# A split between two halves of the second rows, a reordered attention and a shared last norm

## What was changed

At three boundaries (ahead of both second FFNs, and ahead of the shared K/V with the next FFN) the low part of one weight unit is made between the two halves' sums and turns, and SyncE writes and reads one half before the other. At the K/V one, the second half's gain of the next norm stands behind the K/V's low part. In layer 0's attention, `values(1, 0)` stands ahead of the first turn, the last `values` between the two halves of a projection pass, and VectorE's last `combine` ahead of a split. At the end, the mean square's sum goes from GpSimd to VectorE, and the two halves of the last rows are scaled one by VectorE, one by ScalarE, which issues its own store.

```diff
-                o_transposes(0, 0)
                 values(1, 0)
+                o_transposes(0, 0)
...
-                wo(3, 0)
+                wo(3, 0, 0)
                 values(1, 3)
+                wo(3, 0, 1)
                 wo(0, 1)
...
             def x_moved(name):
...
+                in_turn = name in ("ln_ffn2_0", "kv_norm", "ln_ffn2_1")
+                if not in_turn:
+                    out(0)
+                    out(1)
                 for j in range(2):
+                    if in_turn:
+                        out(j)
                     sp.wait_ge(s_x_bounced[j], 16 * (m + 1))
...
-            def residual_turned(key, scale, u_last):
+            def residual_turned(key, scale, u_last, u_between=None):
...
+                    if j == 0 and u_between is not None:
+                        split(u_between)
...
-                            x_gained(name, 1, "kv_norm")
+                            x_gained(name, 1, "kv_norm", halves=(0,))
                             x_lo("kv_norm", 1)
+                            x_gained(name, 1, "kv_norm", halves=(1,))
...
-                residual_turned(("wo", layer), 1.0, u0 - 1)
-                split(u0 + 2)
+                residual_turned(("wo", layer), 1.0, u0 - 1, u0 + 2)
                 split(u0 + 3)
...
+            combine(1, 3)
             split(U_WO_A + 3)
-            combine(1, 3)
...
-            residual_turned(("down", 1), 0.5, U_KV - 1)
-            split(U_FFN1_1 + 1)
+            residual_turned(("down", 1), 0.5, U_KV - 1, U_FFN1_1 + 1)
...
+            pool.wait_ge(s_part_ss, 3)
             nc.gpsimd.tensor_tensor(rstd[:, 1:2], ms[:, 1:2], mhalf[:, 0:1], ALU.pow).then_inc(s_rstd, 1)
...
+            act.wait_ge(s_last_gained, 1)
+            act.wait_ge(s_rstd, rstd_count("final_norm", 1))
+            nc.scalar.activation(xn[:, 1, 0:BANK], xn[:, 1, 0:BANK], ACT.Copy, scale=rstd[:, 1:2]).then_inc(s_last, 1)
+            act.wait_ge(s_last, 1)
+            act.dma_start(out[0, own(1), 0:BANK], xn[:, 1, 0:BANK]).then_inc(s_out, 16)
...
+                if j == 0:
+                    dve.wait_ge(s_res, 1)
+                    nc.vector.tensor_tensor(xn[:, 1, cols], x[:, 1, cols], vec[:, v, cols],
+                                            ALU.mult).then_inc(s_last_gained, 1)
+            dve.wait_ge(s_part_ss, 2)
+            nc.vector.tensor_scalar(ms[:, 1:2], ss_part[:, 0:1], ss_part[:, 1:2], EPS, ALU.add,
+                                    ALU.add).then_inc(s_part_ss, 1)
             dve.wait_ge(s_rstd, rstd_count("final_norm", 1))
-            for j in range(2):
-                cols = slice(BANK * j, BANK * (j + 1))
-                nc.vector.scalar_tensor_tensor(out=xn[:, 1, cols], in0=x[:, 1, cols], scalar=rstd[:, 1:2],
-                                               in1=vec[:, v, cols], op0=ALU.mult, op1=ALU.mult).then_inc(s_xn, 1)
+            nc.vector.scalar_tensor_tensor(out=xn[:, 1, BANK:D], in0=x[:, 1, BANK:D], scalar=rstd[:, 1:2],
+                                           in1=vec[:, v, BANK:D], op0=ALU.mult, op1=ALU.mult).then_inc(s_xn, 1)
```

More of the change, by code:

```diff
@@ L291, in trunk @@
         s_out = sem("s_out")
+        s_part_ss = sem("s_part_ss")
+        s_last_gained = sem("s_last_gained")
+        s_last = sem("s_last")
         block = ctx.enter_context(nc.Block())
@@ L715, in wo @@
                     projected(0, U_WO_A, i, pos, part)
+                values(1, 0)
                 o_transposes(0, 0)
-                values(1, 0)
                 scores(0, 1, 2)
@@ L922, in x_moved, with out @@
                 m = MOVES.index(name)
-                for j in range(2):
+                def out(j):
                     sp.wait_ge(s_x_turned, 2 * m + j + 1)
                     sp.dma_start(x_bounce[j], x_turned[j]).then_inc(s_x_bounced[j], 16)
+                in_turn = name in ("ln_ffn2_0", "kv_norm", "ln_ffn2_1")
+                if not in_turn:
+                    out(0)
+                    out(1)
                 for j in range(2):
+                    if in_turn:
+                        out(j)
                     sp.wait_ge(s_x_bounced[j], 16 * (m + 1))
@@ L1047, in _ @@
             sp.dma_start(out[0, own(0), :], xn[:, 0, :]).then_inc(s_out, 16)
-            for j in range(2):
-                cols = slice(BANK * j, BANK * (j + 1))
-                sp.wait_ge(s_xn, 2 + j)
-                sp.dma_start(out[0, own(1), cols], xn[:, 1, cols]).then_inc(s_out, 16)
+            sp.wait_ge(s_xn, 2)
+            sp.dma_start(out[0, own(1), BANK:D], xn[:, 1, BANK:D]).then_inc(s_out, 16)
             sp.wait_ge(s_out, 16 * 3)
@@ L1582, in _ @@
                 act.wait_ge(s_res, j + 1)
-                nc.scalar.activation(junk[:, cols], x[:, 1, cols], ACT.Square,
-                                     accum_out=ss_part[:, j:j + 1]).then_inc(s_ss, 1)
+                nc.scalar.activation(junk[:, cols], x[:, 1, cols], ACT.Square, scale=1.0 / 32.0,
+                                     accum_out=ss_part[:, j:j + 1]).then_inc(s_part_ss, 1)
+            act.wait_ge(s_last_gained, 1)
[3 more added lines that the diff above has]
+            act.dma_start(out[0, own(1), 0:BANK], xn[:, 1, 0:BANK]).then_inc(s_out, 16)
         @block.vector
@@ L1608, in lo_part, with x_gained @@
                 nc.vector.tensor_tensor(dst, src, hi.bitcast(F32), ALU.subtract).then_inc(s_read[b], 1)
-            def x_gained(name, pos, key, last=True):
-                for j in range(2):
+            def x_gained(name, pos, key, last=True, halves=(0, 1)):
+                for j in halves:
                     y, gain = y_of(name, pos, j), gain_of(name, j)
```

## The computation

```python
for layer in range(DEPTH):
    h = h + 0.5 * swiglu(rms_norm(h, ln_ffn1[layer]), ffn1_w_gate[layer], ffn1_w_up[layer], ffn1_w_down[layer])
    u = rms_norm(h, ln_mix[layer])
    if layer < N_A_LAYERS:
        h = h + diff_attention(u, ...)
    else:
        h = h + swa_sink_attention(u, ..., k_band, v_band, cos, sin)
    h = h + 0.5 * swiglu(rms_norm(h, ln_ffn2[layer]), ffn2_w_gate[layer], ffn2_w_up[layer], ffn2_w_down[layer])
    if layer == N_A_LAYERS - 1:
        k_band, v_band = shared_kv(h, kv_norm, ...)
return rms_norm(h, final_norm)
```

## Where the time went without the edit

| | |
|---|---|
| time, median of 3 | 933.71 us (932.9 to 933.96) |
| profiled execution: its time / its span | 932.57 / 930.2 us |
| granted clock of TensorE | 0.999 |
| busy: PE / DVE / ACT / POOL | 917.6 (99%) / 566.5 (61%) / 461.5 (50%) / 97.2 (10%) us |
| share of the chain that ended last: PE / DVE / ACT | 91% / 7% / 1% |
| `x_bounce` write of a half, 256 KB, issue to landing | 2.0 us (median) |
| `xn<-x_bounce` read of a quarter of a half, 64 KB, issue to landing | 2.0 us (median) |

### One profiled run, no edit

The page is one execution under the profiler, slowest core; times in us unless marked ns, Lnnn a source line. Parts: engine busy times, 40 slices in busy tenths (PEclk is TensorE's granted clock), DMA queues, the critical chain, the costliest instruction groups (busy, mean ns, idle before and its releaser), DMA issues.

```text
span 930.2 us, 11508 instructions
## 1 busy us (share of the span) xinstructions
PE 917.6 (99%) x4267; PEld 752.1 (81%) x4267; DVE 566.5 (61%) x568; ACT 461.5 (50%) x581; POOL 97.2 (10%) x174
## 2 busy tenths in 40 slices
PE   8999999999999999999999999999999999999997
PEld 7888888888877788888888888888876778888885
DVE  5566663564586766665467666654578676765542
ACT  6354643455685545544344454534458555444431
POOL 1650000034311100000004000000040010000000
PEclk9999999999999999999999999999999999999999
DMA  9798776556432688877557778884472188887621
GB/s 317 194 324 254 249 243 221 181 181 226 181 93 89 198 267 261 251 259 232 178 184 237 227 238 254 292 264 162 156 269 94 46 260 255 270 249 282 228 82 46
DMA packets 162235, 197.60 MB, mean 212 GB/s; under 512 B 14296, under 2 KB 133152, under 8 KB 162192
## 3 DMA queue, kind: packets, MB, share of 16 engines
q1 hardware_dynamic: 161664, 196.65, 65.0%
q0 software_dynamic: 512, 0.36, 0.5%
q10 hardware_dynamic: 16, 0.00, 0.0%
HBM read 181.77 MB, written 15.20 MB: 212 GB/s over the span
## 4 chain that ended last, share of the span: by engine, by line
PE 91%; DVE 7%; ACT 1%; issue 0%; POOL 0%; POOLq 0%; DVEq 0%; ACTq 0%
PE bank L450 58%; PE bank L487 18%; PE bank L491 9%; DVE w_lo L1602 3%; PE bank L507 2%; PE bank L641 1%; PE bank L694 1%; DVE xn L1626 1%; PE bank L634 0%; DVE xT_lo L1638 0%; DVE x L1645 0%; PE bank L616 0%; PE bank L672 0%; PE bank L468 0%; DVE shared L1827 0%
## 5 line engine op out<-in xcount | busy, mean ns | idle before, releaser
L1602 DVE TENSOR_TENSOR w_lo<-raw,w_hi 128x2048 fp32r<-128x2048 f32 x154 | 351.6, 2293 | 182.5 <-ACT w_hi L1240 182.1
L1240 ACT ACTIVATE w_hi<-raw 128x2048 fp32r<-128x2048 f32 x154 | 294.6, 1917 | 187.7 <-PE bank L491 100.2
L450 PE MATMUL bank<-w_hi,xT_hi 128*128 128x512 f32 x832 | 326.1, 392 | 2.5 <-DVE w_lo L1909 1.1
L450 PE MATMUL bank<-w_hi,xT_lo 128*128 128x512 f32 x832 | 324.1, 390 | 0.0
L450 PE MATMUL bank<-w_lo,xT_hi 128*128 128x512 f32 x832 | 324.0, 389 | 0.0
L450 PEld LDWEIGHTS bank<-w_hi,xT_hi 128*128 128x128 f32 x832 | 156.2, 188 | 37.9 <-issue 2.2
L450 PEld LDWEIGHTS bank<-w_hi,xT_lo 128*128 128x128 f32 x832 | 156.2, 188 | 32.7
L450 PEld LDWEIGHTS bank<-w_lo,xT_hi 128*128 128x128 f32 x832 | 156.3, 188 | 31.5
L487 PE MATMUL bank<-w_hi,hT_hi 128*128 128x512 f32 x348 | 135.8, 390 | 0.0
L487 PE MATMUL bank<-w_lo,hT_hi 128*128 128x512 f32 x348 | 135.4, 389 | 0.0
L491 PE MATMUL bank<-w_hi,hT_lo 128*128 128x512 f32 x348 | 107.1, 389 | 0.0
(11 more groups left out here) (174 smaller groups left out, 566.5 us busy)
## 6 DMA issues: line engine op xcount, KB each, us to landing
raw<-in_ffn_w_down SPq DMA_DIRECT2D x88, 512.0 KB, 5.5
raw<-in_ffn_w_gate SPq DMA_DIRECT2D x86, 512.0 KB, 5.9
raw<-in_ffn_w_up SPq DMA_DIRECT2D x86, 512.0 KB, 7.0
raw<-in_a_w_qkv SPq DMA_DIRECT2D x24, 512.0 KB, 5.4
h_bounce<-silu SPq DMA_DIRECT2D x40, 256.0 KB, 6.6
xn<-h_bounce SPq DMA_DIRECT2D x160, 64.0 KB, 3.3
raw<-in_a_w_o SPq DMA_DIRECT2D x8, 512.0 KB, 3.8
raw<-in_b_w_q SPq DMA_DIRECT2D x8, 512.0 KB, 5.8
```

The costliest lines, as they stand in the source:

```text
L450: mm = nc.tensor.matmul(bank[b][:, :], xs[:, kt, own(pos)], ws[:, slot(u), cols], start=(kt == 0 and i == 0), stop=(kt == KT - 1 and i == 2))
L1240: nc.scalar.activation(w_parts(u)[0], raw[:, slot(u), :], ACT.Copy).then_inc(s_hi, 1)
L1602: nc.vector.tensor_tensor(lo, raw[:, slot(u), :], hi.bitcast(F32), ALU.subtract).then_inc(s_lo, 1)
```

## Forecast, written ahead of the run

TensorE, busy 99% of the span, was taken to bound the kernel, so only waits and tail count. Terms -0.9 - 0.7 - 0.8 + 2 x 1.7 = +1.0 us gave 934.5 us, within 931.0 to 936.3.

## Timing with the edit

Run time stayed within half a per cent, up by 0.32%.

The changed kernel took 936.31 us (median of 16, 935.13 to 939.16), the kernel before 933.58 us beside it (16, 932.68 to 936.03). The ratio is 1.0032 with a 95% interval of 1.0024 to 1.0039: slower by about 2.7 us, the way that was forecast, but by more than the forecast 934.5 us, and 0.01 us above the range that was given. Of the three outcomes that were given chances, it is the one with 0.25, slower by over 0.2%.

What follows compares the result with a forecast made beforehand.

Steps and rivals of the forecast that it cites:

- the one with 0.25: Whole kernel: slower by over 0.2%, chance 0.25; faster by over 0.2% had 0.20, within 0.2% had 0.55.
- The second half reaches VectorE near 317.3, the second rows are ready near 318.7: Ahead of second FFN: half turned at 311.5 not 309.2, landing about 317.3 not 315.36; second rows ready near 318.7.
- TensorE is later by 1.7 us at each of the two boundaries, the saved wait counted in: Ahead of both second FFNs: TensorE would have come to the second rows at 317.07; they are ready near 318.7.
- Attention gives 0.9 us: Attention: half an output-projection pass behind the last values removes the wait for the second output's eviction, 0.9 us with restart.
- the wait of 0.4 us for the last combine: Attention: the earlier combine only trades this 0.4 us wait for one on the unit's split behind it.
- The boundary at the shared K/V gives 0.7 us: Shared K/V boundary: earlier split and halved gains take most of the 0.6 us wait, 0.7 with the small gap before.
- The end gives 0.8 us: Tail: two multiplies of 1.41 us run side by side and one GpSimd step goes, about 0.8 us.
- the sum of +1.0 us: Whole kernel: -0.9 attention, -0.7 K/V boundary, -0.8 tail, + 2 x 1.7 at the FFN boundaries.
- The strongest way to the other side: FFN boundaries: shorter issues and landings spare TensorE the wait; each gives back about 0.5 us, time about 930.4 us.

Runs made afterwards that it cites:

- the first four experiments: Changed kernel with one edit each: two FFN boundaries undone, 931.79 us; first half's low part earlier, 932.15; both writes ahead of reads, 936.94; nine unused matmuls, 936.65.
- the last two: Changed kernel with eight unused matmuls ahead of the second rows at both FFN boundaries, 935.74 us; the changed kernel once more, 937.06 us.

## Looking back

### Why the prediction was right in direction and too small

**The main cause: the second rows came late at both second FFNs, and TensorE lost time twice over it.** These are the second 128 rows of the kernel, which reach a stage in two halves of 512 columns. Ahead of both second FFNs the change has VectorE make one weight unit's low part (2.2 us) between the two halves' turns, so the second half was turned, written, read and gained 2 us later; VectorE's list had the second half's gain ahead of the first half's low part, so TensorE, which could have begun with the first half, waited 1.9 and 2.1 us. With those two boundaries put back alone the kernel took 931.79 us, 1.9 us less than the kernel before, where the whole change took 2.7 more: the two boundaries cost about 4.6 us. With only VectorE's order turned round there, first half's low part first, it took 932.15 us, and the waits fell from 4.1 to 0.3 us. With both halves written before either is read, the split between the turns kept, it stayed at 936.94 us: that the change writes and reads one half before the other is not to blame.

That VectorE was stuck behind the second half is told by the trace: the first half's high part was done at 315.40, but VectorE began its low part at 317.74, when the second half's gain, 3.07 us behind the first half's, was over. The Trainium skill, page "TensorE: Matmul & The Clock Gate", section "Architectural detail: the array is 16× 32×32, not 1× 128×128", says that VectorE and ScalarE take their instructions strictly first in, first out; this trace agrees, with the 2.34 us between 315.40 and 317.74.

**Step by step.** Times of a boundary are those ahead of layer 0's second FFN. A stretch here runs from TensorE's turn of the first rows ahead of a second FFN to its next such turn, or in the last FFN to its last pass.

- *The second half reaches VectorE near 317.3, the second rows are ready near 318.7.* Right: 317.13, and TensorE started them at 318.48, in a trace whose boundary begins 0.17 us earlier. As written the terms make 316.9 only (a turn at 311.5, a write of 2.0, four reads of 0.46, a landing of 1.6); the trace has 0.33 us between the end of the turn and the issue of the write.
- *TensorE is later by 1.7 us at each of the two boundaries, the saved wait counted in.* This is the step that failed: the lateness was right, but what the wait does to TensorE behind it was put at nothing, without a reason. The lateness by itself is that size: in the profiled execution of the kernel with both halves written before either is read, which has the same two waits and no fall of the clock, the stretches are 1.76 and 1.90 us longer than before. In the changed kernel's profiled execution the granted clock fell to half after each wait, and eight or nine matmuls in a row took 0.43 us each and not 0.23; there the stretches are 3.31 and 3.49 us longer, so a fall costs about 1.6 us. It did not come every time. Of the changed kernel's 28 executions, 10 had a mean clock of 0.999, with a median of 935.70 us; 14 had 0.997, with 937.05; 4 had 0.995, with 938.02. Both profiled executions are among these 4, and each shows two falls; that 0.997 stands for one fall is an estimate from them. With the two boundaries put back, with VectorE's order turned round, or with the wait filled, none of 42 executions had 0.997 or less.
- *Attention gives 0.9 us, by half a pass of the output projection put behind the last values.* It gave 1.15: the wait for the output's eviction went, and the wait of 0.4 us for the last combine was exchanged for one of 0.3 on the split behind it, as forecast.
- *The boundary at the shared K/V gives 0.7 us, by the earlier split and the halved gains.* It gave 0.71.
- *The end gives 0.8 us, by the two halves of the last rows scaled side by side.* Mis-sized, a second failure: 0.20. The last store was indeed issued 0.8 us earlier, counted from the start of the last pass, but the two halves' stores, now side by side on two queues, took 2.4 and 2.7 us to land; before, one after the other on one queue, the median was 2.0.

So the sum of +1.0 us (the forecast of 934.5 us is 0.8 over the 933.71 before) is by the traces +1.6 without a fall of the clock (1.76 + 1.90 - 1.15 - 0.71 - 0.20) and +4.7 with two (3.31 + 3.49 less the same). The measured median, +2.7, lies between, as the clocks of the executions do: of the 1.7 us that the sum missed, the end accounts for 0.6 and the falls for about 1.1, an estimate. It is no finer than the executions allow: the ten at 0.999 have a median 2.1 us over the kernel before and not 1.6, and they spread over 2.1 us. That the clock's fall is a cost of its own was tried by filling the wait with matmuls that nothing uses: at the first boundary the stretch then took 180.09 us against 181.76 beside it, though the second rows came only 0.1 us earlier, and all 22 executions of the two such kernels kept a clock of 0.998 or more. Their medians, 936.65 us with nine matmuls and 935.74 with eight, against 936.31 and 937.06 for the change, do not settle the size in the whole time: slow reads at the second boundary took part of it back in both traces, and whether the filler brings these on stays open.

The strongest way to the other side was that the second half lands early enough, each boundary gives back 0.5 us and the kernel takes about 930.4 us. The half did not land earlier; with VectorE's order turned round its lateness hardly mattered any more, and still the time was 932.15 us and the two stretches were 0.24 us shorter and 0.25 us longer than before. So the 0.5 us was not given back. Against a steady 0.227 us from one matmul's start to the next, TensorE there lost 0.42 us at the first boundary, and 0.75 with the boundaries put back; at the second it lost 0.81 and 0.82. It now came to the fourth weight unit and to the second half just as, or just before, they were ready.

### What to carry to other kernels

Before a transfer's source is made later to shorten another wait, follow that transfer to the engine that needs it: here a wait of 0.5 us was removed at the price of a half that came 2 us late. Where a tile arrives in halves, and an engine takes its list in order, let it finish the first half before the instruction that waits for the second: here that took the waits from 4.1 us to 0.3. And a gap in TensorE's work can cost more than its length: look at the granted clock behind it, which here added about 1.6 us to a gap of 2 us.

### What was not expected of the hardware

- The same wait of 2 us is followed by a fall of the clock in some executions and not in others: in the changed kernel's profiled execution both waits (1.93 and 2.13 us) were, in that of the kernel with both halves written before either is read, neither was (1.94 and 2.14). In the changed kernel's trace no other wait of TensorE is listed for 29 us ahead of the first and 440 us ahead of the second. In the fall, matmuls of 512 columns start 0.427 us apart, eight or nine in a row; at full clock 0.227. The level is 1.2 GHz of 2.4: the granted clock reads 0.50.
- The Trainium skill, page "TensorE: Matmul & The Clock Gate", section "Wait — 56ns, not 53.3ns?", gives 426.7 ns from start to start for 512 columns at the lower clock; this trace agrees, 0.427 us. At the full clock it gives 215.7 ns, and here the records show 0.227 us in steady passes; the measurement decides.
- Two stores of 256 KB issued within 0.04 us of each other on two engines' queues landed after 2.4 and 2.7 us in all seven traces of the changed kernel and its variants; whether that is for going side by side or for the queues they are on, no run tells apart.
- The kernel before has a few executions at a mean clock of 0.996 as well (4 of 30 beside the first four experiments, with a median of 936.09 us against 933.6 for the rest, and 2 of 23 beside the last two); no trace was taken of one, so where its clock falls stays open.
